# First loads in halves, last two experts' down products together, wider last squares

**Profile.** One profiled execution on the slowest core, in us unless ns is written; L12 is line 12 of the kernel. 1 busy time (PEld: TensorE's weight loads), 2 busy tenths in 40 slices (PEclk: granted clock), 3 DMA queues, 4 the chain that ended last, 5 costly groups with the idle time before them and its releaser, 6 DMA issues.

```text
span 1224.7 us, 14724 instructions
## 1 busy us (share of the span) xinstructions
PE 1158.7 (95%) x6454; PEld 604.2 (49%) x6454; DVE 344.8 (28%) x663; ACT 253.7 (21%) x411; POOL 22.7 (2%) x40
## 2 busy tenths in 40 slices
PE   4999999999999999999999999999999999999985
PEld 4999999999333343333334333333333333333321
DVE  4865987664110111101011210101010101010101
ACT  3456666535000010000001110000000000000002
POOL 3000000201000000000000000000000000000000
PEclk9999999999999999999999999999999999999999
DMA  9953444869999999999999999999999999999993
GB/s 250 292 173 121 155 139 148 268 228 413 378 428 427 429 428 428 427 427 427 427 427 429 427 428 427 429 428 427 428 428 426 428 428 428 427 427 429 428 427 155
DMA packets 73642, 449.84 MB, mean 367 GB/s; under 512 B 6876, under 2 KB 47912, under 8 KB 48872
## 3 DMA queue, kind: packets, MB, share of 16 engines
q1 hardware_dynamic: 72920, 447.03, 89.3%
q0 software_dynamic: 656, 1.84, 0.6%
HBM read 447.80 MB, written 1.05 MB: 367 GB/s over the span
## 4 chain that ended last, share of the span: by engine, by line
PE 63%; DMA 31%; DVE 2%; ACT 2%; issue 1%; SPq 0%; DVEq 0%; ACTq 0%
DMA slot<-in_w_gate_up 30%; PE pj L1202 21%; PE pj L1047 17%; PE gb L1226 12%; PE gb L1189 3%; PE pt L1233 2%; PE s L1233 2%; PE pj L1214 1%; PE ga L1189 1%; PE gb L1219 1%; PE pj L1195 1%; DMA mix<-in_w_in 1%; DVE w_lo L666 1%; ACT w_hi L448 1%; PE s L1089 1%
## 5 line engine op out<-in xcount | busy, mean ns | idle before, releaser
L1202 PE MATMUL pj<-slot,GL 128*64 128x512 f32 x2048 | 453.6, 595 | 30.8 <-DMA slot<-in_w_gate_up 30.6
L1202 PEld LDWEIGHTS pj<-slot,GL 128*64 128x64 f32 x2048 | 141.1, 137 | 326.8 <-issue 263.5
L934 DVE TENSOR_SCALAR x_sb<-pj 128x512 f32<-128x512 f32 x32 | 22.1, 691 | 730.4 <-PE pj L1202 730.4
L1226 PE MATMUL gb<-slot,x_sb 128*64 128x512 f32 x1024 | 226.8, 595 | 0.0
L1226 PEld LDWEIGHTS gb<-slot,x_sb 128*64 128x64 f32 x1024 | 70.7, 137 | 135.8 <-issue 135.8
L1047 PE MATMUL pj<-hT_hi,w_hi 128*128 128x256 f32 x448 | 128.8, 288 | 8.7 <-DVE hT_lo L671 7.6
L1047 PE MATMUL pj<-hT_hi,w_lo 128*128 128x256 f32 x448 | 127.2, 284 | 0.0
L572 ACT ACTIVATE x_sb<-x_sb 128x512 f32<-128x512 f32 x32 | 20.1, 630 | 512.8 <-DVE x_sb L934 512.8
L1047 PE MATMUL pj<-hT_lo,w_hi 128*128 128x256 f32 x448 | 125.3, 280 | 0.0
L666 DVE TENSOR_TENSOR w_lo<-mix,w_hi 128x1024 fp32r<-128x1024 f32 x80 | 96.1, 1242 | 49.3 <-ACT w_hi L448 45.1
L448 ACT ACTIVATE w_hi<-mix 128x2048 fp32r<-128x2048 f32 x40 | 76.4, 1911 | 88.4 <-PE pj L1047 82.3
(11 more groups left out here) (277 smaller groups left out, 957.2 us busy)
## 6 DMA issues: line engine op xcount, KB each, us to landing
slot<-in_w_gate_up SPq DMA_DIRECT2D x128, 2048.0 KB, 44.7
slot<-in_w_down SPq DMA_DIRECT2D x63, 2048.0 KB, 43.7
mix<-in_w_in SPq DMA_DIRECT2D x28, 1024.0 KB, 6.5
mix<-in_w_lru_out SPq DMA_DIRECT2D x4, 1024.0 KB, 5.0
mix<-in_w_fox_out SPq DMA_DIRECT2D x4, 1024.0 KB, 5.0
mix<-in_w_o SPq DMA_DIRECT2D x4, 1024.0 KB, 5.9
slot<-in_w_down SPq DMA_DIRECT2D x2, 1024.0 KB, 46.8
x_sb<-in_x SPq DMA_DIRECT2D x2, 512.0 KB, 4.5
```

Of the source, the lines that this page charges most:

```text
L934: v.tensor_scalar(gate, pj[0][:, :], LIMIT, None, ALU.min).then_inc(gate_ready, 1)
L1202: last = mm(pj[q // 2][h:h + SLOTS, :], hg[:, c, i, :], w[:, q * 512:(q + 1) * 512], start=False, stop=(c == GU_CHUNKS - 1))
L1226: last = mm(gb[h:h + SLOTS, :], actT[:, f % 4, f // 4, :], w[:, a * D + q * 512:a * D + (q + 1) * 512], start=False, stop=(f == KT - 1))
```

**Starting point.**

| what | before |
|---|---|
| time, median of 3 | 1227.17 us |
| profiled execution: time, span | 1226.6 us, 1224.7 us |
| granted TensorE clock, mean | 0.998 |
| TensorE matmul busy | 1158.7 us (95%) |
| ScalarE busy, VectorE busy | 253.7 us, 344.8 us |
| read from HBM | 447.80 MB, mean 367 GB/s over the span |
| transfer rate in most slices after 340 us | 427 to 429 GB/s |
| TensorE idle ahead of gate/up matmuls (L1202), ended by a gate/up piece's arrival | 30.6 us |
| last gate/up piece's arrival to the end of the span | 1196.7 to 1224.7 us |

**Reference program.**

```python
def moe_ffn(h, w_router, b_router, w_gate_up, b_gate_up, w_down, b_down):
    ...
    for e in range(N_EXPERTS):
        gu = t @ w_gate_up[e] + b_gate_up[e]
        gate = jnp.minimum(gu[:, :D_FF], SWIGLU_LIMIT)
        up = jnp.clip(gu[:, D_FF:], -SWIGLU_LIMIT, SWIGLU_LIMIT)
        glu = gate * jax.nn.sigmoid(SWIGLU_ALPHA * gate)
        y = ((up + 1.0) * glu) @ w_down[e] + b_down[e]
        out = out + combine[:, e:e + 1] * y
...
        x = x + moe_ffn(rmsnorm(x, g_ffn), w_router, b_router, w_gate_up, b_gate_up, w_down, b_down)
    return rmsnorm(x, g_final)
```

**Modification.** The 12th and 16th piece are loaded as two 1 MB transfers each; the first waits for one chunk of the slot's last user, the second for both. Pieces are ordered by a list in which the last two experts' gate/up pieces come first and then both down parts; TensorE follows that order, and the last activation gets a buffer of its own. The banks of each tile become one PSUM tensor of 1024 columns, squared by one instruction, and the root of a tile follows its own square. Outputs are stored in four 256 KB transfers. The diff, its core:

```diff
...
 W_IN_COL = {C_LRU: 0, C_K: 3072, C_Q: 2048, C_V: 4096, C_LG: 1024, C_GL: 5136, C_GF: 6160}
 F_COL = 5120
 assert MIX_CHUNKS % MIX_RING == 0
+PIECES = [(e, m) for e in range(N_EXP - 2) for m in range(EXP_PIECES)]
+PIECES += [(e, m) for lo, hi in ((0, GU_PIECES), (GU_PIECES, EXP_PIECES)) for e in (N_EXP - 2, N_EXP - 1) for m in range(lo, hi)]
+PLACE = {em: q for q, em in enumerate(PIECES)}
 N_SLOTS = 11
 SCRATCH = 4096
 SLOT_OF = [q % N_SLOTS for q in range(ALL_PIECES)]
...
     USER_BEFORE.append(LAST_USER.get(_s))
     USES.append(SLOT_OF[:_q + 1].count(_s))
     LAST_USER[_s] = _q
+EARLY_HALVES = [N_SLOTS, N_SLOTS + GU_PIECES]
+HALVED = EARLY_HALVES + [ALL_PIECES - 1]
 NVEC = 72
 V_GMIX, V_CONVW, V_CONVB, V_BRG, V_BIG, V_LAM, V_GFFN = 0, 8, 40, 48, 56, 64, 72
...
         bgu_part = alias("bgu_part", [P, 1024], F32R, gl_at + 4 * 1024)
         bdn_part = alias("bdn_part", [P, 512], F32R, gl_at + 4 * 512)
         gfin_b = slot[END_SLOT][:, 0:D]
-        junk = slot[END_SLOT][:, D:D + 512]
+        junk = [slot[END_SLOT][:, D:2 * D], yo[:, 1, :]]
         gate = flat(x_sb)[:, 0:512]
         sig = flat(x_sb)[:, 512:1024]
...
         actT = flat(x_sb)[:, 1536:2048].rearrange("p (j h s) -> p j h s", h=2, s=SLOTS)
         Y = sb("Y", [P, 512])[:, :]
         hg = flat(GL)[:, 0:1024].rearrange("p (k i s) -> p k i s", k=KT, i=2)
+        actT_end = flat(GL)[:, 0:512].rearrange("p (j h s) -> p j h s", h=2, s=SLOTS)
         selWT = flat(GL)[:, 1024:1536].rearrange("p (i n) -> p i n", i=2)
         sel = flat(GL)[:, 1536:1792].rearrange("p (t i s) -> p t i s", t=TT, i=2)
         selW = alias("selW", [P, TT, 2, P], F32, bias_at)
...
         nothing = stat[:, 68:69]
         pj = [bank("pj0"), bank("pj1")]
-        ps = [bank("s0"), bank("s1")]
-        pt, po = bank("pt"), bank("po")
+        acc_pair = [ctx.enter_context(nc.psum_tensor(n, [P, 1024], F32)) for n in ("s", "pt")]
+        ps, (pt, po) = ([both[:, 0:512], both[:, 512:1024]] for both in acc_pair)
         ga, gb = bank("ga"), bank("gb")
         ob = [po, ga]
         acc = [[ps[0], ps[1]], [pt, po]]
...
             def load_piece(e, m, s):
                 sp.dma_start(slot[s][:, :], piece_src(e, m)).then_inc(loaded[s], 16)
-            def load_last_piece(e, m, s):
-                sp.dma_start(slot[s][:, 0:CHUNK], piece_src(e, m)[:, 0:CHUNK]).then_inc(loaded[s], 16)
-                sp.dma_start(slot[s][:, CHUNK:], piece_src(e, m)[:, CHUNK:]).then_inc(end_loaded, 16)
+            def load_in_halves(q, s):
+                src = piece_src(*PIECES[q])
+                if q in EARLY_HALVES:
+                    sp.wait_ge(chunk_done, MIX_CHUNKS + 2 * USER_BEFORE[q] + 1)
+                else:
+                    sp.wait_ge(chunk_done, MIX_CHUNKS + 2 * USER_BEFORE[q] + 2)
+                sp.dma_start(slot[s][:, 0:CHUNK], src[:, 0:CHUNK]).then_inc(loaded[s], 16)
+                sp.wait_ge(chunk_done, MIX_CHUNKS + 2 * USER_BEFORE[q] + 2)
+                sp.dma_start(slot[s][:, CHUNK:], src[:, CHUNK:]).then_inc(half_loaded[HALVED.index(q)], 16)
             def mix_split(c):
                 sp.wait_ge(lo_front_ready, c + 1)
...
             def load_expert_piece(q):
                 s = SLOT_OF[q]
+                if q in HALVED:
+                    return load_in_halves(q, s)
                 if USER_BEFORE[q] is None:
                     free_after[slot_at[s]]()
                 else:
                     sp.wait_ge(chunk_done, MIX_CHUNKS + 2 * USER_BEFORE[q] + 2)
-                (load_piece if q + 1 < ALL_PIECES else load_last_piece)(q // EXP_PIECES, q % EXP_PIECES, s)
+                load_piece(*PIECES[q], s)
             for c in range(MIX_CHUNKS):
                 if c == 2:
...
                             load_piece(e, m, m)
             sp.end_ifs()
             for t in range(TT):
-                sp.wait_ge(final_ready, 2 * t + 2)
-                sp.dma_start(out[0, t * P:(t + 1) * P, :], yo[:, t, :]).then_inc(out_stored, 16)
-            sp.wait_ge(out_stored, 16 * TT)
+                for h in range(2):
+                    sp.wait_ge(final_ready, 2 * t + h + 1)
+                    sp.dma_start(out[0, t * P:(t + 1) * P, h * 512:(h + 1) * 512],
+                                 yo[:, t, h * 512:(h + 1) * 512]).then_inc(out_stored, 16)
+            sp.wait_ge(out_stored, 16 * TT * 2)
         @block.gpsimd
...
                 act.wait_ge(gate_ready, n + 1)
                 act.activation(sig, gate, ACT.Sigmoid, scale=ALPHA).then_inc(sig_ready, 1)
-            def actT_copy(n):
+            def actT_copy(n, to=actT):
                 act.wait_ge(act_transposed, n + 1)
-                act.activation(actT, pj[0][:, :].rearrange("p (j h s) -> p j h s", h=2, s=SLOTS), ACT.Identity).then_inc(actT_ready, 1)
+                act.activation(to, pj[0][:, :].rearrange("p (j h s) -> p j h s", h=2, s=SLOTS), ACT.Identity).then_inc(actT_ready, 1)
             def selWT_copy(p):
                 act.wait_ge(selw_transposed, p + 1)
...
             act.wait_ge(bdn_split, 1)
             hg_copy(0)
-            for n in range(N_EXP):
+            for n in range(N_EXP - 1):
                 sigmoid_of(n)
                 if n % 2 and n + 1 < N_EXP:
                     hg_copy(n // 2 + 1)
...
                     if n:
                         act.wait_ge(scattered, TT * n)
                     selWT_copy(n // 2)
-                if n == N_EXP - 1:
-                    act.wait_ge(flag_ready, 1)
-                    over = act.value_load(flag_i[0:1, 0:1], min_val=0, max_val=1)
-                Y_copy(n)
+                if n < N_EXP - 2:
+                    Y_copy(n)
+            sigmoid_of(N_EXP - 1)
+            act.wait_ge(chunk_done, MIX_CHUNKS + ALL_CHUNKS - DN_CHUNKS)
+            act.activation(Y, gb[:, :], ACT.Identity).then_inc(y_ready, 1)
+            actT_copy(N_EXP - 1, actT_end)
+            act.wait_ge(flag_ready, 1)
+            over = act.value_load(flag_i[0:1, 0:1], min_val=0, max_val=1)
+            Y_copy(N_EXP - 1)
             with act.If(over > 0):
                 with act.Fori(1, ROUNDS) as r:
                     with act.Fori(0, PAIRS) as p:
...
             act.wait_ge(gfin_loaded, 16)
             for t in range(TT):
                 act.wait_ge(scattered, TT * N_EXP - 1 + t)
-                for h in range(2):
-                    act.activation(junk, acc[t][h][:, :], ACT.Square,
-                                   accum_out=stat[:, 40 + 2 * t + h:41 + 2 * t + h]).then_inc(sumsq3, 1)
-                    act.wait_ge(sumsq3, 2 * t + h + 1)
-            for t in range(TT):
-                act.wait_ge(sum3_ready, t + 1)
+                act.activation(junk[t], acc_pair[t][:, :], ACT.Square, accum_out=stat[:, 66 + t:67 + t]).then_inc(sumsq3, 1)
+                act.wait_ge(sumsq3, t + 1)
                 act.activation(stat[:, 64 + t:65 + t], stat[:, 66 + t:67 + t], ACT.Sqrt, scale=1.0 / D,
                                bias=epsc[:, 0:1]).then_inc(rms3, 1)
...
                                 gb[:, :].rearrange("p (m i n) -> p m i n", m=2, i=2),
                                 gain[:, KT // 4:, :].unsqueeze(3).broadcast_to([P, KT // 4, 2, P]), ALU.mult).then_inc(hgb_ready, 1)
-            def glu_of(n):
-                dve.wait_ge(chunk_done, n * EXP_CHUNKS + (MIX_CHUNKS + GU_CHUNKS))
+            def glu_of(n, chunks=None):
+                dve.wait_ge(chunk_done, n * EXP_CHUNKS + (MIX_CHUNKS + GU_CHUNKS) if chunks is None else chunks)
                 v.tensor_scalar(gate, pj[0][:, :], LIMIT, None, ALU.min).then_inc(gate_ready, 1)
                 v.tensor_scalar(up, pj[1][:, :], LIMIT, -LIMIT, ALU.min, ALU.max).then_inc(up_ready, 1)
                 dve.wait_ge(gate_ready, n + 1)
...
             hg_copy(0)
             build_sel(1)
             for n in range(N_EXP):
-                glu_of(n)
+                glu_of(n, MIX_CHUNKS + ALL_CHUNKS - 2 * DN_CHUNKS if n == N_EXP - 1 else None)
                 if n == 0:
                     find_overflow()
                 p = n // 2 + 1
...
             dve.wait_ge(gfin_loaded, 16)
             for t in range(TT):
-                dve.wait_ge(sumsq3, 2 * t + 2)
-                v.tensor_tensor(stat[:, 66 + t:67 + t], stat[:, 40 + 2 * t:41 + 2 * t], stat[:, 41 + 2 * t:42 + 2 * t],
-                                ALU.add).then_inc(sum3_ready, 1)
                 dve.wait_ge(rms3, t + 2)
                 link(v.reciprocal(stat[:, 44 + t:45 + t], stat[:, 64 + t:65 + t]))
                 for h in range(2):
...
                                                up.rearrange("p (r i) -> p i r", i=4)[:, j, :], ident[:, :])
                 last.then_inc(act_transposed, 1)
-            def down(i, chunk_at):
+            def down(i, chunk_at, actT=actT):
                 mm(gb[:, :], onehot[:, i, :], bdn[:, :], start=True, stop=False)
                 for c in range(DN_CHUNKS):
                     w = chunk_at(GU_CHUNKS + c)
...
             gather_half(0)
             gather_half(1)
```

(36 more changed lines are left out.)

**Estimate beforehand.** The weight stream at 428 GB/s was taken to set the pace, then TensorE, final norm and stores the end. 4.1 us (front gain included) plus 1.6 us for norm and stores, off 1227.2, gave 1221.5 us, range 1219.2 to 1224.6.

**Outcome.** About level: a run takes 0.34% less time than it did.

The changed kernel takes 1223.44 us, the median of 10 runs (1220.77 to 1226.24), against 1227.56 us for the kernel before (10 runs, 1225.66 to 1229.03). The ratio is 0.9966, 95% interval 0.9957 to 0.9975: by the ratio 4.2 us less, with 3.1 to 5.3 us in the interval. The profiled execution is the shortest of the ten: 1220.77 us with a span of 1219.0 us, 5.7 us under the span before (1224.7 us). So the two traces differ by more than the two kernels do, and part of what they show has to be chance.

What follows compares the result with a forecast made beforehand.

Steps and rivals of the forecast that it cites:

- the loads in halves: First expert, 12th and 16th piece: a half waiting for one chunk is issued 1.8 us earlier; 1.8 us off the stream's end.
- the order of the last two experts: Last experts: the second-last down piece pair is met last, about 1195.0; last down ends 1208.7, 4.1 us earlier, front gain included.
- the norm: Final norm: wide squares, a first root not waiting for the second tile's squares, and two vanished VectorE sums save 1.2 us.
- the stores: End of the kernel: the last store shrinks from 512 to 256 KB, saving 0.4 us.
- 0.6 us copy: Last experts' chain: the copy of Y, between the down matmuls and the four scatters, takes 0.6 us.
- the last transfer does not bind: End of the weight stream: the last transfer, landing near 1204, no longer binds but is close.
- the front: Weight stream near 309 us: runs some 3.8 us short of 428 GB/s, then continuous, so 1.8 us comes off its end.
- its way to the other side: Weight stream: halves leave queues uneven, stream ends 5 us later, about 1230 us with the norm's gain; slower given 0.03.
- the sums: Final norm: two sums on VectorE vanish, part of the norm's 1.2 us.

Runs made afterwards that it cites:

- the second trace of the changed kernel: The changed kernel run again unaltered, beside the kernel before on one chip: 1223.06 us (5 runs), ratio 0.9966.

**Why the prediction was right in direction and range, and which of its steps failed.**

The measured 1223.44 us lies in the stated 1219.2 to 1224.6 us, 1.9 us above the 1221.5 us forecast. Of the 5.7 us forecast, 4.2 us came (3.1 to 5.3 us). The range was wide enough to hold the miss of one whole term: the forecast took off 1.8 us for the loads in halves, 2.3 us for the order of the last two experts, 1.2 us for the norm and 0.4 us for the stores, and the first and the last of these did not come.

**The main cause of the gain is the new order of the last two experts.** Alone on the kernel before it took off 3.2 us in the medians (1224.42 against 1227.61 us) and 3.6 us by the ratio (0.9971, 0.9961 to 0.9981); taken out of the changed kernel it gave 3.2 us back (1226.28 against 1223.06 us). Both orders wait last for a piece with two down pieces behind it, at the same place in the stream. In the old order its gate/up matmuls are followed by the activation, for which the critical chain stands 3.03 us on VectorE and ScalarE, and then by transposes, two scatters, the bias and the last down. In the new order the last expert's activation runs beside the down matmuls of the expert before, and 3.65 us of those, 0.68 us of transposes, 1.99 us for four scatters, the bias and the last down are all that follows. The forecast put this chain at 13.7 us with a 0.6 us copy where the transposes stand; the copy runs beside them. The traces show 16.03 us from that arrival to the end of the last down before, and 13.85 to 13.86 us in the traces of the new order: 2.2 us, for the 2.3 us forecast. This step was right, and so was the remark that the last transfer does not bind.

**It gave more in the medians than in the traces, and the prediction had no term for that.** In the old order TensorE stands idle for about 2 us, waiting for the last activation. In two of three traces of that order the granted clock then fell from 1.00 to a mean of 0.62 or 0.79 over 1203 to 1207 us, and the stretch took 17.5 us instead of 16.0. In five traces of the new order it was 1.00 there each time. The order thus gives 2.2 us where the clock holds and 3.7 us where it falls, and the 3.6 us by the ratio (2.3 to 4.8 us) lies between. How often it falls is not shown, and so neither is that the clock accounts for the rest: three traces are few.

**The step that failed is the front: "As the stream is continuous afterwards, I take 1.8 us off its end."** The weight stream runs dry near 309 us, when all slots are full and the first expert has only begun to free them. The prediction issued the first half of the 12th piece 1.8 us sooner and carried those 1.8 us to the end. The halves alone gained nothing (1228.65 against 1227.61 us, ratio 1.0005, 0.9994 to 1.0015, so a gain of over 0.7 us is outside the interval), and without them the rest of the change was 0.5 us slower, less than the interval tells. The first half is indeed issued 1.7 us sooner, and the 12th piece is complete 10.0 to 10.9 us after the first gate/up matmul instead of 11.2 to 11.5 us. But the stream is not continuous afterwards. The 13th piece waits for its own slot and is issued no sooner, and between 8 and 14 us after that matmul the kernels with halves move 2.10 to 2.48 MB where those with whole pieces move 2.58 to 2.59 MB. The 13th piece lands after 16.1 to 16.4 us with whole pieces, and after 15.4, 16.5, 17.3, 17.4 and 17.6 us with halves: at the very next piece the gain is gone in four of five traces. From the first gate/up matmul to the last piece waited for it took 889.66 to 889.90 us with whole pieces and 889.06 to 891.02 us with halves, 889.8 and 890.0 us in the mean.

What goes with the loss are the shares of a piece, which land apart. A piece is done when the last of its sixteen has landed. In the hole all kernels bring them together, to 0.6 to 1.1 us with whole pieces and 0.9 to 1.5 us at the first half; the 13th piece then keeps that spread with whole pieces and has 1.3 to 3.2 us with halves, and among the kernels with halves those with the greater spread later on have the longer stretch to the last arrival, but for 0.04 us between two. This is what the prediction had named as its way to the other side, uneven queues; it priced that at 5 us of loss where it merely cancelled 1.8 us of gain. The Trainium skill, *DMA: Bandwidth & Descriptors*, section "Why a DMA increments its semaphore by 16 and not by 1", states that a transfer runs on up to 16 DMA engines that finish independently and that only the full count means all data landed. The traces agree, with sixteen counts spread over 0.6 to 10.2 us. Why the shares come apart again at the 13th piece was not tried; that the spread causes the late arrival rests on the traces and on halves alone, not on a run that evens the queues.

**The norm was sized too small and the stores too large; together 1.9 us for the 1.6 us forecast.** From the end of the last down to the last product it was 8.87 us before (1212.76 to 1221.63) and 6.69 us after (1209.42 to 1216.11): 2.2 us, not 1.2. Two things make it up. The first tile's products begin 1.63 us after ScalarE is free for the squares instead of 3.29 us, since the root of that tile no longer stands behind the squares of the second: 1.66 us. Part of this is the wide square, from whose start to the end of its accumulator read 1.10 us pass, against 1.38 us for two narrow ones that start 0.70 us apart with the semaphore between them; the prediction gave it 0.2 us a tile. And before, VectorE took the second tile's sum only behind the first tile's products, so that this sum, the root and the reciprocal left 0.63 us between the products of the two tiles; after the change it is 0.11 us. The prediction counted the sums but not this round trip. The Trainium skill, *ScalarE: Activation LUTs*, section "What ACT_TABLE_LOAD costs", gives 186 ns and 0.833 ns an element for an activation with immediate operands; by it, as an estimate, 1039 ns for 1024 columns and 612 ns for 512. The traces are near it, with 1.00 to 1.01 us and 0.58 to 0.60 us.

The four smaller stores brought nothing: from the last product to the end of the span it was 3.0 us in the four traces with two stores, and 2.9, 3.2, 3.4 and 3.7 us in the four with four. The last store does land sooner after its issue, 2.08 us for 256 KB against 2.28 us for 512 KB. But it is issued 0.44 to 1.27 us after the last product instead of 0.37 us, because the second of the four takes 0.95 to 1.79 us to issue where the first takes 0.35 us, and those behind it wait. Why it takes so long is open. The forecast 0.4 us is absent and perhaps 0.3 us was lost. In all, the stretch after the last down took 11.9 us in the four traces of the old norm and stores, and 9.6, 9.9, 10.1 and 10.4 us, 10.0 in the mean, in the four of the new. With norm and stores put back the kernel took 1225.81 us, 2.75 us more than the changed one; norm and stores were not separated by a run.

**The sum from the traces:** 2.2 us (order) + 1.9 us (norm and stores) + 0 (halves) = 4.1 us, against 4.2 us measured. The first pair of traces showed 5.7 us, which looks like the forecast, but 0.6 us of it is a first expert that started earlier after mixers that nobody touched, and 0.6 us is a stretch of 889.10 us that lies at the low end of the five runs with halves (889.06 to 891.02 us). The run times do not add up as well. The order alone gave 3.6 us (2.3 to 4.8 us), which leaves 0.6 us of the 4.2 us for norm and stores, while putting these back cost 2.75 us; and with halves and the new norm but the old order only 0.4 us of the 1.9 us showed (ratio 0.9997, 0.9988 to 1.0006). The last has a fall of the clock in its trace (1.5 us) and a stretch of 891.02 us. With intervals of 1 us or more to either side of each ratio, the shares of order and norm are known no better than that; whether halves cost something on average, as the 1.0 us between the medians of halves alone and of before suggests, stays open.

**What to carry to other kernels.**

Near the end of a weight stream, order the last transfers so that whatever arrives last has the shortest chain of work behind it, and so that TensorE has matmuls to run while the other engines compute: here that one reordering gave the largest part of the gain. Do not price an earlier load by its issue time or by mean GB/s; ask whether the load behind it can be issued sooner too, and when the slowest share of the next piece that is waited for lands. A smaller last store helps only if its issue does not queue behind the others. And before a difference between two traces is credited to a change, subtract the part that lies ahead of the change.

**What the runs showed of the hardware that was not expected.**

- The sixteen shares of a 2 MB load come apart, and in steps rather than steadily. In the kernel before the counts are 0.8 us apart at 333 us, 1.8 us at 339 us, 2.1 us from 364 us on, 3.0 us at 551 us, 4.4 us at 768 us and 6.1 us at 999 us; the three kernels with whole pieces all jump at 551 to 552, 768 to 769 and 999 to 1001 us, by 1.1 to 1.6 us, and stand at 6.4 to 6.7 us between 1100 and 1170 us. What happens at those places was not looked into.
- The last 6 us of the stream before run at 180 to 250 GB/s, half the rate. Of the last transfer's sixteen shares eight have landed by 1201.9 us and the other eight between 1204.6 and 1206.5 us, so by then about half of them have nothing left to move.
- A dry spell of the stream of some 4 us brings the shares together again, from 1.8 to 3.3 us down to 0.6 to 1.1 us.
- The granted clock fell to its lower level, 1.2 GHz, for a short time in some runs and not in others of the same kernel. Ahead of the first expert it fell in three of eight traces (0.89 in the mean of 295 to 310 us), and that expert then started at 308.35 to 308.57 us instead of 305.70 to 307.38 us. It did not fall for want of work: in the second trace of the changed kernel TensorE was busy for all of the 7.5 us from 291 to 298.5 us at 1.00, and the mean from 298.5 to 302 us is 0.52. In the kernel before TensorE was as busy from 285 to 295 us (9.74 of 10 us), and it shows 1.00 from 295 to 310 us. Why it falls in one run and not in another is open.
- A store in halves is no faster at the end: 256 KB stores ended 2.9 to 3.7 us after the last product, 512 KB stores 3.0 us after it.
